# Trunk layer on eight cores: conditioning and halo rows as products in four column groups, gates through DRAM, four bias buffers

## What was changed

The products of a conditioning block now take the two condition columns, padded to 32, as weights, and run the block's 512 columns as four column groups of 128 at four places of the array; gates use the same form. The result lies on 4x32 partitions; a shift or scale is then transposed by VectorE in blocks of 32. Halo rows take the same form: all of their work (output product, norms, residual) is done on [128, 256] instead of [2, 1024], with two small products that sum the squares over the groups. Blocks 6 to 11 all move into the prompts' attention. Gates are written to DRAM and read back by one DMA that spreads them to all partitions. The bias table of the neighbourhood attention has four buffers, not two, all loaded ahead of the samples' pairs that use them. The inputs `xh`, `cst` and `gateb` are larger (128 rows each), and both gate tables are loaded at the start. Cut to its core:

```diff
-    ("xp", [512, D]), ("xw", [NW, D]), ("xh", [2, D]),
+    ("xp", [512, D]), ("xw", [NW, D]), ("xh", [128, 256]),
     ("ckt", [128, 5, 256]), ("cv", [128, 2, 640]),
-    ("cst", [128, 304]), ("w_mod", [12, 128, 4096]), ("gateb", [2, 2, 2048]),
+    ("cst", [128, 438]), ("w_mod", [12, 128, 4096]), ("gateb", [2, 128, 512]),
...
-    wp += [("gt", 4), ("gt", 5)]
-    wp += [("qbO", c) for c in range(4)] + [("kbW", 0), ("kbW", 1), ("vbW",), ("vx",)] + [("vaW", t) for t in range(6)]
+    wp[4:4] = [("gt", 4), ("gt", 5)]
+    wp[12:12] = [("cm", 8), ("cm", 9)]
+    wp += [("qbO", c) for c in range(4)] + [("cm", 6), ("cm", 7), ("kbW", 0), ("kbW", 1), ("vbW",), ("vx",)]
+    wp += [("vaW", 0), ("vaW", 1), ("gt", 10), ("gt", 11)] + [("vaW", t) for t in range(2, 6)]
...
-    fill = [[("wo", 0, 0)], [("wo", 0, 1), ("cm", 6)], [("wo", 1, 0), ("ns", 10)], [("wo", 1, 1), ("cm", 7), ("t2", 0)],
-            [("wo", 2, 0), ("ns", 11)], [("wo", 2, 1), ("t2", 1), ("cm", 8)], [("cm", 9), ("wo", 3, 0), ("ns", 12)],
-            [("wo", 3, 1), ("t2", 2), ("mod2",)]]
+    fill = [[("wo", 0, 0)], [("wo", 0, 1)], [("wo", 1, 0), ("ns", 10)], [("wo", 1, 1), ("t2", 0)],
+            [("wo", 2, 0), ("ns", 11)], [("wo", 2, 1), ("t2", 1)], [("wo", 3, 0), ("ns", 12)],
+            [("wo", 3, 1), ("t2", 2)]]
...
-    s += [("ns", 13), ("gt", 10), ("gt", 11), ("t2", 3), ("m2P",)]
-    s += [("wo", 6, 0), ("wo", 6, 1), ("wo", 4, 0), ("wo", 4, 1), ("ns", 14), ("wo", 5, 0), ("wo", 5, 1), ("ns", 15)]
-    s += [("up", 0), ("t2", 6), ("up", 1), ("ns", 16), ("t2", 4), ("up", 2), ("t2", 5), ("m2O",)]
+    s += [("ns", 13), ("t2", 3), ("m2P",)]
+    s += [("wh",), ("wo", 4, 0), ("wo", 4, 1), ("h1",), ("wo", 5, 0), ("wo", 5, 1), ("ns", 14)]
+    s += [("up", 0), ("h2",), ("ns", 15), ("t2", 4), ("up", 1), ("t2", 6), ("t2", 5), ("up", 2), ("m2O",)]
...
+    gsc = nc.dram_tensor("gsc", [2, 2, D], F32, kind="Internal")
...
+        def by_quarter(st, rows, cols, o):
+
+            for kc in range(8):
+                for g in range(4):
+                    ins = pe.e.matmul(ps[BANKS[st][0]][32 * g:32 * g + 32, o:o + 128], lhsT=rows(kc), rhs=cols(kc, g), start=(kc == 0),
+                                      stop=(kc == 7), tile_position=(0, 32 * g), skip_group_check=True)
+            return ins
+
         def condition(st):
 
             jc = st[1]
             pe.wait_ge(act_norm, "sT")
             pe.wait_ge(l_wm[mod_slot(jc)], jc)
-            for ct in range(4):
-                o = (jc % 2) * 8 + ct * 2
-                for kc in range(8):
-                    ins = pe.e.matmul(ps[BANKS[st][0]][:, o:o + 2], lhsT=wm[mod_slot(jc)][:, kc, ct * 128:(ct + 1) * 128], rhs=sT[:, kc, :],
-                                      start=(kc == 0), stop=(kc == 7))
-            ins.then_inc(pe_cm.h, pe_cm.tick(st))
-
-        def gate(st):
-            jc = st[1]
-            pe.wait_ge(l_wm[mod_slot(jc)], jc)
-            for kc in range(8):
-                ins = pe.e.matmul(ps[BANKS[st][0]][0:2, :], lhsT=sT[:, kc, :], rhs=wm[mod_slot(jc)][:, kc, :], start=(kc == 0), stop=(kc == 7))
-            ins.then_inc(pe_cm.h, pe_cm.tick(st))
+            by_quarter(st, lambda kc: sT[:, kc, :], lambda kc, g: wm[mod_slot(jc)][:, kc, g * 128:(g + 1) * 128],
+                       0).then_inc(pe_cm.h, pe_cm.tick(st))
+
+        def halo_rows(st):
+
+            pe.wait_ge(l_wo, "all")
+            pe.wait_ge(dve_attn, "otnH")
+            for hf in range(2):
+                ins = by_quarter(st, lambda kc: OTnH[:, kc, :], lambda kc, g: wo[:, kc, hf * 512 + g * 128:hf * 512 + (g + 1) * 128], 128 * hf)
+            ins.then_inc(pe_wo.h, pe_wo.tick(st))
+
+        def halo_sum(col, o):
+
+            return pe.e.matmul(ps[BANKS[("wh",)][0]][:, o:o + 1], lhsT=selH, rhs=smH[:, col:col + 1], start=True, stop=True, skip_group_check=True)
...
+                n = CMS.index(st)
+                dve.e.transpose(out=cmT[n % 2][:], in_=ps[BANKS[st][0]][:, 0:128]).then_inc(dve_norm.h, dve_norm.tick(("cmT", jc)))
+                dve.wait_ge(dve_norm, ("cmT", jc))
+                dve.e.tensor_tensor(out=AB[:, w, ab, o:o + 8].rearrange("p (c r) -> p c r", r=2),
+                                    in0=cmT[n % 2][:].rearrange("p (c r) -> p c r", r=32)[:, :, 0:2],
+                                    in1=bcol[:, w, ab, o:o + 8].rearrange("p (c r) -> p c r", r=2), op=ALU.add).then_inc(dve_norm.h, dve_norm.tick(st))
...
+                if g == 5:
+                    dve.wait_ge(dve_attn, ("otn", g))
+                    dve.e.tensor_copy(out=OTnH[:, :, 1:3], in_=OTnO[:, :, 0:NO:NO - 1]).then_inc(dve_attn.h, dve_attn.tick("otnH"))
...
+            elif k == "h1":
+                dve.wait_ge(l_xh, "in")
+                dve.wait_ge(act_y, "hrs1")
+                dve.e.scalar_tensor_tensor(out=yH[:], in0=ps[BANKS[("wh",)][0]][:, 0:256], scalar=smH[:, 3:4],
+                                           in1=bg[0][:, 0, :, :].rearrange("p h n -> p (h n)"), op0=ALU.mult, op1=ALU.mult).then_inc(dve_y.h, dve_y.tick("hy"))
+                dve.wait_ge(dve_y, "hy")
+                dve.e.tensor_tensor(out=xH[:], in0=xH[:], in1=yH[:], op=ALU.add).then_inc(dve_y.h, dve_y.tick("hx"))
+                dve.wait_ge(dve_y, "hx")
+                dve.e.scalar_tensor_tensor(out=jH[:], in0=xH[:], scalar=1.0, in1=xH[:], op0=ALU.mult, op1=ALU.mult,
+                                           accum_out=smH[:, 1:2]).then_inc(dve_y.h, dve_y.tick("hsq2"))
+            elif k == "h2":
+                dve.wait_ge(act_y, "hrs2")
+                dve.e.tensor_scalar_mul(out=xnH[:], in0=xH[:], scalar1=smH[:, 5:6]).then_inc(dve_norm.h, dve_norm.tick("xnH"))
...
-            elif k == "gt" and st[1] < 6 or k == "cm" and st[1] >= 6:
+            elif k in ("gt", "cm") and st in MODS[:6]:
                 pool.wait_ge(pe_cm, st)
-                load_mod(st[1] + 2)
+                load_mod(MODS[MODS.index(st) + 2][1])
...
+                    pool.wait_ge(pe_cm, ("gt", 11))
+                    load_hb(2)
+                    load_hb(3)
                     pool.wait_ge(pe_pj, LAST_PROJ)
                 if n >= NUP - 1 and nwu < 10:
                     load_up(nwu)
                     nwu += 1
-                if n >= NUP + 4 and n < NUP + 6:
-                    i = n - NUP - 4
-                    pool.wait_ge(pe_qk, NUP + UNITS_O.index((i, "u3")))
-                    load_hb(i + 2)
...
+        def load_gates(w):
+            sp.wait_ge(s_g[w], "all")
+            src = bass.AP(gsc, w * 2 * D, [[0, 128], [1, 2 * D]])
+            sp.e.dma_start(out=Gbc[:].rearrange("p r n -> p (r n)"), in_=src).then_inc(l_gate[w].h, l_gate[w].tick("all", 16))
+
         sp.e.dma_start(out=cst[:], in_=di["cst"].ap()).then_inc(l_cst.h, l_cst.tick("all", 16))
         for t in range(4):
             load_x(xP[:, t, :], di["xp"].ap()[t * 128:(t + 1) * 128, :], l_xp[t])
-        sp.e.dma_start(out=bg[0][:].rearrange("r h b n -> r (h b n)"), in_=di["gateb"].ap()[0]).then_inc(l_bg[0].h, l_bg[0].tick("all", 16))
+        for w in range(2):
+            sp.e.dma_start(out=bg[w][:].rearrange("p b h n -> p (b h n)"), in_=di["gateb"].ap()[w]).then_inc(l_bg[w].h, l_bg[w].tick("all", 16))
...
-            elif k == "gt":
-                w, hf = st[1] // 6, st[1] % 2
-                if w == 1:
-                    for y in (6, 4, 5):
-                        sp.wait_ge(dve_y, ("yst", y))
+            elif k == "gt" and st[1] % 2 == 1:
+                w = st[1] // 6
                 sp.wait_ge(dve_norm, ("gate", st[1]))
                 for rr in range(2):
-                    src = bass.AP(bg[w], rr * 2048 + hf * 1024, [[2048, 1], [0, 128], [1, 512]])
-                    sp.e.dma_start(out=Gbc[:, rr, hf * 512:(hf + 1) * 512], in_=src).then_inc(l_gate[w].h, l_gate[w].tick("all", 16))
-            elif st == ("qk", NUP + len(UNITS_O) - 1):
-                sp.wait_ge(pe_qk, st[1])
-                sp.e.dma_start(out=bg[1][:].rearrange("r h b n -> r (h b n)"), in_=di["gateb"].ap()[1]).then_inc(l_bg[1].h, l_bg[1].tick("all", 16))
+                    src = bass.AP(bg[w], rr * 512, [[32 * 512, 4], [128, 2], [1, 128]])
+                    sp.e.dma_start(out=gsc.ap()[w, rr].rearrange("(h g n) -> g h n", h=2, g=4), in_=src).then_inc(s_g[w].h, s_g[w].tick("all", 16))
+                if w == 0:
+                    load_gates(0)
+            elif st == ("wo", 5, 1):
+                for y in (3, 4, 5):
+                    sp.wait_ge(dve_y, ("yst", y))
+                load_gates(1)
```

More of the change, by code:

```diff
@@ L201, in bank_table @@
         k = st[0]
-        if k in ("ns", "mod", "mod2", "m2P", "m2O", "fin"):
+        if k in ("ns", "mod", "m2P", "m2O", "fin", "h1", "h2"):
             continue
@@ L221, in bank_table @@
             b = (2 * (st[1] - 4) + st[2],)
+        elif k == "wh":
+            b = (7,)
         elif k == "t2" and st[1] >= 4:
@@ L224, in bank_table @@
         elif k == "up":
-            b = (2 * UP_PP[st[1]], 2 * UP_PP[st[1]] + 1)
```

(131 more changed lines are left out.)

10 lines of the change are left out of this document (4 added, 6 removed).

## What the kernel has to compute

```python
def reference(...):
    sh1, sc1, gt1, sh2, sc2, gt2 = split(silu(cond) @ w_mod + b_mod, 6)   # cond: c_ctx for prompts, c[b] for samples
    h = rmsnorm(x, g_mix_pre) * (1 + sc1) + sh1
    qa, ka, va, qb, kb, vb = split(h @ w_in)
    # prompts: full attention over 256 tokens; samples: neighbourhood attention with bias (heads a)
    # and sliding window attention with sinks (heads b), both also over 256 cached keys
    o = concat(rmsnorm(oa, g_a), rmsnorm(ob, g_b)) @ w_out
    x = x + gt1 * rmsnorm(o, g_mix_post)
    h = rmsnorm(x, g_ffn_pre) * (1 + sc2) + sh2
    u = conv3(h @ w_up) ; gate, val = split(u)
    x = x + gt2 * rmsnorm((silu(gate) * val) @ w_down, g_ffn_post)
    return x_prompt, x_sample, and the prompts' new keys and values
```

## The kernel as it stood

| what | value |
|---|---|
| time, median of 3 runs | 490.45 us |
| the runs | 480.55, 490.45, 520.76 us |
| profiled execution, span of the slowest core (core 6) | 479.0 us |
| spans of the eight cores | 468.2 to 479.0 us |
| busy: PE, DVE, ACT, POOL | 77%, 43%, 40%, 22% |
| DMA, first four of 40 slices | 173, 199, 167, 153 GB/s, busy share 0.8 to 0.9 or more |
| stretch 250 to 289 us: PE, DVE busy; granted clock | 26.64 us, 26.31 us; 0.81 |

### One profiled run, no edit

How to read it: one execution, slowest core, us unless ns; L and a number is a source line. 1 busy time by engine, 2 the same in 40 slices (tenths; PEclk the granted TensorE clock), 3 DMA queues, 4 the chain that set the end, 5 groups by cost and what they waited for, 6 DMA issues and landing times.

```text
span 479.0 us, 7138 instructions; the slowest of 8 cores (468.2 to 479.0 us)
## 1 busy us (share of the span) xinstructions
PE 367.0 (77%) x2521; PEld 194.8 (41%) x2556; DVE 208.3 (43%) x338; ACT 192.7 (40%) x346; POOL 104.0 (22%) x137
## 2 busy tenths in 40 slices
PE   0024838989966987595867858969999999599994
PEld 0023414545543343243432325635656556144441
DVE  1112104614452302333237665946778777222242
ACT  3230105676653273445532404625554554131211
POOL 7000301102371111111110101534444334100000
PEclk9999959979998897879878958979999999799998
DMA  8999999950599999647991199999999200002112
GB/s 173 199 167 153 277 226 173 200 152 1 111 117 121 117 160 147 96 89 123 155 182 40 29 136 61 27 130 166 164 175 172 42 0 2 0 5 84 44 46 88
DMA packets 20079, 54.52 MB, mean 114 GB/s; under 512 B 1862, under 2 KB 8262, under 8 KB 18376
## 3 DMA queue, kind: packets, MB, share of 16 engines
q0 software_dynamic: 12976, 39.97, 50.5%
q1 hardware_dynamic: 6204, 10.95, 16.0%
q10 hardware_dynamic: 864, 3.15, 1.9%
HBM read 86.16 MB, written 5.77 MB: 192 GB/s over the span
## 4 chain that ended last, share of the span: by engine, by line
PE 67%; DMA 8%; issue 7%; DVE 7%; ACT 5%; POOL 3%; another core or an unknown queue 2%; ACTq 0%; DVEq 0%; POOLq 0%
PE pp L631 24%; PE pp L468 12%; PE pp L698 12%; DMA wka<-w_a 8%; PE pp L670 5%; PE pp L623 3%; PE pp L578 2%; DVE ytmp L917 2%; DVE junk L885 1%; PE pp L460 1%; PE pp L595 1%; PE pp L559 1%; ACT PT L820 1%; PE pp L656 1%
## 5 line engine op out<-in xcount | busy, mean ns | idle before, releaser
L631 PE MATMUL pp<-h2T,wu 128*128 128x260 bf16 (+1 forms) x690 | 121.3, 336 | 8.8 <-issue 4.3
L631 PEld LDWEIGHTS pp<-h2T,wu 128*128 128x128 bf16 x704 | 70.3, 100 | 58.0 <-issue 12.8
L860 ACT ACTIVATE ta<-pp,cst_s 128x772 f32<-128x772 f32 x44 | 43.5, 993 | 61.8 <-PE pp L631 61.8
L698 PE MATMUL pp<-wd,aT 128*128 128x512 bf16 x259 | 59.6, 391 | 5.7 <-POOL aT L1147 5.4
L1147 POOL TENSOR_TENSOR aT<-ta,ta 128x772 bf16<-128x772 f32 x22 | 40.1, 1824 | 89.4 <-DVE ta L1041 55.9
L1038 DVE SCALAR_TENSOR_TENSOR ta<-pp,cst_s,ta 128x771 f32<-128x771 f32 x44 | 44.9, 1019 | 27.8 <-ACT ta L860 27.8
L820 ACT ACTIVATE PT<-pp 128x516 bf16<-128x516 f32 (+5 forms) x52 | 41.5, 812 | 32.5 <-PE pp L543 13.7
L460 PE MATMUL pp<-identb,xn 128*128 128x128 bf16 (+1 forms) x136 | 13.3, 256 | 45.6 <-DVE xn L890 36.6
L1041 DVE SCALAR_TENSOR_TENSOR ta<-pp,cst_s,ta 128x771 f32<-128x771 f32 x44 | 44.9, 1021 | 4.6
L698 PEld LDWEIGHTS pp<-wd,aT 128*128 128x128 bf16 x264 | 26.4, 100 | 38.7 <-issue 9.3
L1123 POOL TENSOR_TENSOR sq<-OT 128x256 bf16<-128x256 f32 (+1 forms) x24 | 14.7, 612 | 103.7 <-DVE OT L996 103.7
(11 more groups left out here) (166 smaller groups left out, 483.4 us busy)
## 6 DMA issues: line engine op xcount, KB each, us to landing
wm<-w_mod POOLq DMA_DIRECT2D x12, 1024.0 KB, 25.7
wu<-w_up POOLq DMA_DIRECT2D x22, 512.0 KB, 12.2
wd<-w_down POOLq DMA_DIRECT2D x11, 512.0 KB, 22.7
HB<-nabias POOLq DMA_DIRECT2D x4, 580.5 KB, 11.1
xP<-xp SPq DMA_DIRECT2D x4, 512.0 KB, 16.5
xws<-xw ACTq DMA_DIRECT2D x4, 512.0 KB, 16.1
wo<-w_out POOLq DMA_DIRECT2D x1, 2048.0 KB, 14.5
Gbc<-bg SPq DMA_DIRECT2D x8, 256.0 KB, 27.1
```

Source lines behind the costliest of these rows:

```text
L631: ins = pe.e.matmul(pu[:, lo:hi], lhsT=wu[g % NWU][:, kc, gv, :], rhs=h2T[:, kc, lo:hi], start=(kc == 0), stop=(kc == 7))
L698: ins = pe.e.matmul(pd[:, hf * 512:(hf + 1) * 512], lhsT=aT[:, g, c0:c0 + 128], rhs=wd[:, g, hf * 512:(hf + 1) * 512], start=(g == 0), sto ...
L860: act.e.activation(out=ta[g % 2][gv][:], in_=pp[UP_PP[u % 4]][:, 0:NH2], func=AF.Identity, bias=cbT[:, ch:ch + 1], scale=cwT[:, ch, 1:2]). ...
```

## Measured

New time over old: 0.9885, so faster.

The kernel after the change takes 475.09 us (median of 15 runs) where the kernel before takes 480.55 us; the ratio is 0.9885, with a 95% interval of 0.9854 to 0.9916. It is faster, by less than 2%. Of the first three runs of the kernel before, two fell in a slower state of the chip that lengthens some executions of any kernel; the ratio compares runs outside it.

The account below looks back on a forecast made before the run. TensorE was taken to bound most of the touched stretch, with a DMA at its start and a VectorE and ScalarE chain before the FFN. Terms 3 + 4 + 2 - 6 - 6 - 4 = -7 us took 480.55 to 473 us, between 461 and 487.

Parts of the forecast that it names:

- The start: Before the first projections: wider tables and both gate tables add about 0.65 MB ahead of the weights, costing 3 us.
- The gates: Spreading gates by way of DRAM instead of from SBUF: half of two TensorE stalls comes back, 4 us saved.
- two stalls: TensorE stalls without visible releaser, 3.6 us and 4.34 us, in or close behind the gates' spreading from SBUF.
- The blocks moved into the prompts' attention: In the prompts' attention: four added blocks and two gates cost 4 us, blocks that arrive late 2 us.
- The samples' attention: Four blocks leave, about 4 us, with bank waits of 6.5 us, part returning at transposes: 6 us saved.
- two bank waits: TensorE's waits ahead of two blocks in the samples' attention, 6.5 us, to go with the blocks, partly returning at transposes.
- The passage before the FFN: Between samples' attention and FFN: smaller halo work, its wide norm out of the way, both gates gone: 6 us saved.
- The way to the other side: Blocks 6, 7, 10 and 11 all late behind `w_out`: four 5 us waits, no stall gain, about 493 us; slower given 0.12.

## Review

### Why the prediction was right in its sum and wrong in its terms

**Main cause.** The kernel became faster because the gates are no longer spread to 128 partitions by DMAs that read one SBUF partition 128 times. With that part alone put into the kernel before, the time fell to 0.985 of it (471.99 us), as far as with the whole change (0.989); with the spread from SBUF put back into the changed kernel, the time rose to 1.043, since it then also held up the moved blocks. The rest of the change adds no further gain: without the move of the blocks it brings about 5 us more (466.65 us), and the move takes about 8 us back (475.09 us). The spread runs at 27 GB/s while it holds the DMA engines 90% of the time, and for 16 to 21 us no weight moves on any core, although loads of weights have been issued; from DRAM the same 1 MB lands in about 10 us. Seven of the eight cores had a stall of TensorE of 3.0 to 4.9 us in the up products near the end of the second spread, and the up stage took 117.5 us; it took 110.1 us after the change.

The Trainium skill (DMA: Bandwidth & Descriptors, Where 436 GB/s comes from) counts 16 SBUF ports of 32 bytes at 850 MHz each; one of them would then carry 27.2 GB/s, an estimate from that page. The trace agrees with its 27 GB/s. That the port of the one source partition is the limit was not tested; the size of the pieces is ruled out, since 2 KB packets that read DRAM took 0.096 us and those of the spread 1.07 to 1.11 us.

**The start: right.** About 0.65 MB more at the head of the DMA queues was to cost 3 us; by the shapes it is 0.70 MB, which at the 170 to 200 GB/s of the forecast is 3.5 to 4.1 us. The first projection starts 2.9 us later. The kernel with the gates alone changed, whose head is that of the kernel before, starts it 0.8 us later than that one, so the 2.9 us are good to about 1 us.

**The gates: right in mechanism, too small.** The forecast gave the spread half of two stalls, 4 us. With the gates alone changed, the mean of the cores fell by 5.7 us in the up stage (117.5 to 111.8) and by 2.9 us in the prompts' attention (67.0 to 64.1). The stall itself was 4.34 us on the core that was read, and the products behind it ran at the lower clock, as two later pieces of the chain of the kernel before show (start us, us, what):

```profile
317.90 7.09 PE pp L631 x28
...
334.20 8.22 PE pp L631 x49
```

The first 28 products took 253 ns each (7.09 / 28) at a mean granted clock of 0.66, later ones 168 ns (8.22 / 49) at 1.00. The forecast priced half of the stalls and left out the clock behind them.

How the spread stops TensorE is seen in the traces of all cores. One queue brings packets of 16 KB of instructions. On the seven cores that stall, the packet due in the spread lands 54 to 57 us after the one before; on the eighth it is 49 us, and with the gates alone through DRAM 29 to 33 us. TensorE goes on 1.2 to 1.6 us after that packet has landed, in these seven stalls and in the seven of 3.5 to 7.8 us with the spread put back, and it stops at the same place of the program on every core, at a product that waits for no semaphore. So it is not a late weight that holds it. The Trainium skill (Runtime: NRT & Kernel Launch, Instruction fetch mechanics) says that an engine's instruction memory is refilled in blocks of 16 KiB through a DMA queue of its own; the instruction packets of the trace, 21 of 0.34 MB in all on one queue of the kernel before, or 16 KB each, agree. That TensorE had run out of instructions is read from these traces; no run changed the instructions alone.

**The blocks moved into the prompts' attention: the step that failed.** The forecast counted 4 us for their products and 2 us for blocks that come late. Against the same kernel with the blocks left at their places the prompts' attention grew by 17.3 us (63.5 to 80.8). With the blocks moved but the loads of the later ones left out it took 63.3 us in a single run, so the products were free in effect, and the loads cost all. The forecast had the sizes the wrong way round: it priced what TensorE does and not what it waits for, which was 12.7 to 15.9 us on the eight cores and not 2 us. Two buffers hold the blocks, so a load is issued only when the block two places earlier is done, and from 110 to 116 us the DMA engines moved 10 GB/s or less; in the changed kernel the second of two loads issued at 114 and 117 us was waited for until 131.7 us, and those issued at 151.6 and 152.7 us, with `w_out` issued ahead of them at 139 us, until 167.4 and 172.3 us. GpSimd, which issues them in its own order of work, issued these last two 3.4 and 2.8 us after the products that freed their buffers had ended (148.2 and 149.9 us). TensorE stood still for 12.7 us on the slowest core and then ran part of the rest at the lower clock (0.85 granted against 0.97).

**The samples' attention: right in direction, too small.** The forecast was 6 us saved, the four blocks' own 4 us and part of two bank waits. It was 10.6 us. On the two slowest cores TensorE's busy time there fell from 61.66 to 54.30 us, more than the 3.8 us of the four blocks, with a granted clock of 0.89 against 0.84; the rest is waits, 6.5 us of one kind gone and 3.0 us of another come (the transposes that now need those banks: 6.7 to 9.7 us).

**The passage before the FFN: right in direction, too large.** The forecast was 6 us saved from smaller halo work and the gates; it was 2.0 us. The timeline of the changed kernel (start us, us, instruction, and in brackets the idle time ahead of it and what ended it) shows two places where the gain went:

```profile
264.21 1.90 PE L533 MATMUL pp<-wo,OTnH 128*32 128x128 bf16 x64 [1.39 <-ACT h2T L788]
...
283.32 3.19 PE L658 MATMUL pp<-h2T,wu 128*128 128x512 bf16 x7 [0.22 <-issue]
...
284.20 0.75 DVE L938 TENSOR_SCALAR xn<-xO,smN 128x1024 bf16<-128x1024 f32 x1 [0.86 <-ACT smN L808]
...
287.31 0.64 PE L478 MATMUL pp<-identb,xn 128*128 128x128 bf16 x8 [0.59 <-ACT h2T L788]
```

The halo rows' products wait for the bank of the prompts' last transpose. Later an up product that was meant as filling runs at the lower clock (7 products in 3.19 us, 0.50 granted), and the transposes of the last tile, whose input is ready at 284.95 us, start at 287.31 us, behind it, the halo rows' own two transposes and ScalarE's copy of these. The passage is a chain of VectorE and ScalarE steps: what TensorE saves in it counts only where it is the last to arrive. TensorE's wait for the tiles' norms grew from 5.4 us in the kernel before to 11.9 us after (us in total, times, longest us):

```profile
PE pp L460 <- DVE xn L890: 5.4, 2, 3.5
```

```profile
PE pp L478 <- DVE xn L938: 11.9, 2, 6.1
```

**The sum.** The forecast was 473 us, between 461 and 487 us, most likely within 2%; the time was 475.09 us. That it came so close is luck, since the terms missed on both sides: the move cost the prompts' attention 17.3 us where 6 us were forecast, and the passage gave 4 us less, while the samples' attention gave about 5 us more, the gates about 5 us more (5.7 + 2.9 where 4 were forecast), and 2 to 3 us came from stages that the forecast left alone (another 1.7 us in the up stage, 0.7 us behind it). Those 1.7 us lie in the first 24 up products, which took 4.2 to 5.4 us with the gates alone changed and 2.82 us on all eight cores after the whole change.

The way to the other side that the forecast named, blocks that come late behind `w_out` in four waits of 5 us, came in part: three or four waits on each core, 12.7 to 15.9 us in all (on the slowest core for blocks 9, 10 and 11). The 493 us given for that way are about 496 us when the forecast's own terms are added up, and the gates, the samples' attention and the up stage kept the time from going there.

With the blocks and their two bias buffers left as before and all else of the change kept but the early load of the second gate table, the kernel took 0.973 of the time before. So the move, with the four bias buffers and the early table that came with it, gives back more than half of what the rest of the change brings (0.973 to 0.989).

### What to carry to other kernels

Price a moved load by when its bytes can be there, not by the work that uses it: with two buffers, a block can't be issued before the block two places earlier is used up, and every large load that is issued ahead of it counts, as does the work of the engine that issues it. A transfer that is off every engine's path can still stop all others; look for stretches in which the DMA engines are busy and move little. A stall of TensorE costs more than its length, since part of what followed it here ran at the lower clock.

### What the runs showed of the hardware

- A DMA that reads one SBUF partition 128 times ran at 27 GB/s and held the 16 engines 90% of the time; no packet of another queue passed in 7 us of it, and none of the weights that had been issued in 16 to 21 us. The same 1 MB, spread from DRAM, landed in 9.6 us.
- While that spread held the DMA engines, the 16 KB packets of instructions stayed away too: TensorE stopped for 3.0 to 4.9 us on seven cores, at the same instruction, and went on 1.2 to 1.6 us after the packet had landed.
- 32 products with 32 columns of weights and 128 moving columns, in four column groups, took 0.63 us at a granted clock of 1.00 and 1.04 us at 0.50, where 32 products with 128 columns of weights and 2 moving columns took 0.94 us at 1.00 and 0.99 us at 0.52:

```profile
112.45 0.63 PE L533 MATMUL pp<-wm,sT 128*32 128x128 bf16 x32
```

- After the whole change the up stage took 110.1 us on all eight cores; before, with the spread beside it, 112.6 to 120.1 us.
